# One adaLN weight unit instead of two behind each projection unit, and eight adaLN units together ahead of the output projection, in a two-layer diffusion backbone

## Chip, cores and metric

The kernel runs on one NeuronCore of a Trainium2 chip. The metric is device time in microseconds (us) of one execution. The kernel before took 1763.9 us as the median of three runs (1762.84 to 1764.82). Durations below come from one profiled execution of it.

## Reference, cut to what matters

The program is a backbone of two layers over 256 latent and 256 context tokens of width 1024. The first layer, which the change touches, computes

```
m_x = silu(c) @ w_mod[l] + b_mod[l]          # 6144 columns: six vectors of 1024
m_c = silu(c_ctx) @ w_mod[l] + b_mod[l]
sh1, sc1, g1, sh2, sc2, g2 = split(m, 6)
h   = rmsnorm(x) * (1 + sc1) + sh1           # needs the first two vectors
u   = h @ w_in[l]                            # 2048 columns: rec, gelu, values, gates
...                                          # GLU and 31-tap convolution; gated recurrence, both directions
x   = x + g1 * (concat(lru, conf) @ w_out[l])
f   = rmsnorm(x) * (1 + sc2) + sh2
x   = x + g2 * swiglu(f)
```

The second layer has the same mixer and a top-2-of-8 mixture of experts. All is float32.

## The kernel before, in words

**A list of weight units sets the order.** `weight_units` (L111) writes out the order in which weights are used, and `UNITS` is its result. A unit is 1 MB: ("win", l, i) is 256 columns of the input projection, ("wout", l, i) 256 columns of the output projection, ("ad", 0, q) a quarter of the rows of 1024 columns of the first layer's adaLN matrix `w_mod`. Units ad 0 to 7 give the shift and scale of the first norm, and have tiles of their own (`first_mod`). Ad 8 to 23 give the gate of the mixer and what the feed-forward part needs; the first user of their result is the residual of the output projection. In the text, w0 to w7 are the eight input projection units of the first layer, a8 to a23 its later adaLN units. Before, two a-units stand behind each w-unit: w0, a8, a9, w1, a10, a11, and so on to w7, a22, a23, and then four output projection units (wout 0 to 3).

**Every engine walks the same list in order**, and each has its own queue:

- SyncE (L499 to 508) issues the load of each unit into one of three `raw` tiles. The load of a unit waits until the unit three places ahead of it in the list is through with its tile: for a w- or wout-unit when VectorE has written `w_lo` (`lo_done`), for an a-unit when TensorE has multiplied it (`mm_done`). Loads are issued in the order of the list.
- ScalarE, at the top of its pass for unit u, calls `hi(u + 2)`, which waits for the load and rounds the unit to `w_hi` (L670). It does nothing for an a-unit. After that come, for unit u, the norm (`modulate`, at w0), the recurrence's gate sigmoids, `row_out` (at a11, a15, a19 and a23, it copies four a-units' summed row out of the bank, when the last of the four is multiplied), `decays` of the recurrence, and then the drains of unit u's own projection banks, which wait for TensorE.
- VectorE, at the top of its pass for unit u, calls `lo(u + 2)`, which waits for `w_hi` and writes `w_lo` (L1040). Then come the norm (at w0, with the reciprocal of L1096), `recurrence`, `rec_conv`, `conv_out` (L1168) and the GLU products (`glu_pad`, L1298) with `tap_diags` (L1157), and at the end of the pass `scan_inputs`.
- TensorE multiplies each w-unit in two halves of 24 matmuls (L1600, a float32 product split in three), each a-unit in 8 matmuls (L1704), and at w3, w5, w6 and w7 a gate map of the recurrence behind each half (L1613). Behind w2, w3, w5 and w6 stands one of four 31-tap convolutions (L1630).
- GpSimd's queue carries each pair of GLU rows to a scratch tensor in HBM (`glu_rows`, L626), waits until both have landed, and reads each channel block back four times, shifted, into the one tile `glu_by_taps` (L634). The convolution waits for that tile.

Some work is placed by distance in the list and not by name: `lru_at(u, 1)` puts the sigmoids, decays and `scan_inputs` of a channel block one place behind w3, w5, w6 and w7, `lru_at(u, 2)` puts the recurrence two places behind them, and `conv_outs` empties the bank of a convolution two places behind its w-unit. A convolution waits for `conv_out` of the one before it, as they share a bank.

**Ahead of the output projection** (`mix`), ScalarE calls `hi(wout 2)` and VectorE `lo(wout 2)` before either begins on the product of scan and gelu gate (`h`, L1221), from which TensorE's next large block of matmuls starts. `hi(wout 0)` and `hi(wout 1)` stand at the last two a-units.

Of the kernel before, what the change touches and what calls it, by code (L numbers as in the profile page):

```python
# [110 lines left out]
def weight_units():  # L111

    units = [("ad", 0, q) for q in range(8)]
    for i in range(8):
        units += [("win", 0, i), ("ad", 0, 8 + 2 * i), ("ad", 0, 9 + 2 * i)]
    units += [("wout", 0, i) for i in range(4)]
    ffn, j = [], 0
    for g, n in enumerate(FFN_GROUPS):
        for _ in range(n):
            ffn += [("f1", g, j), ("f3", g, j)]  # L120
            j += 1
        ffn += [("f2", g, i) for i in range(4)]
    for n, unit in enumerate(ffn):
        units.append(unit)

        if n < 16 and n % 2 == 0:
            units.append(("ad", 1, n // 2))
        elif 16 <= n < 32:
            units.append(("ad", 1, n - 8))
    units += [("win", 1, i) for i in range(8)]  # L130
    units += [("wout", 1, i) for i in range(4)]
    return units


UNITS = weight_units()


# [1903 lines left out]
```

How the kernel before makes its waits and increments, by code:

```python
        @block.sync  # L477
# [10 lines left out]
            def zero_slots(u):  # L488
                b = u - AT[("f1", 0, 0)]
                blocks = [(rows, n) for rows in (xs, ys) for n in range(SLOT_ROWS // CAP)]
                if b == 0:
                    sp.wait_ge(sem["memset_done"], 1)
                for rows, n in blocks[2 * b:2 * b + 2] if b >= 0 else ():
                    src = zeros[:, :].unsqueeze(1).to_broadcast([P, D // P, P])
                    inc(sp.dma_start(rows[n * CAP:(n + 1) * CAP, :].rearrange("p (k n) -> p k n", n=P), src), "slots_zero", 16)
            for u, (kind, a, i) in enumerate(UNITS):
                zero_slots(u)
                if u == KD:
                    inc(sp.dma_start(rt[:, :, :], moe_router[0].rearrange("(k p) e -> p k e", p=P)), "router_in", 16)
                    inc(sp.dma_start(iota[:, :], consts[:, K_IOTA:K_IOTA + CAP]), "router_in", 16)
                if u >= KD + RING and UNITS[u - RING][:2] == ("ad", 0):
                    sp.wait_ge(sem["mm_done"], MM[UNITS[u - RING]])
                elif u >= KD + RING:
                    sp.wait_ge(sem["lo_done"], LO[u - RING])
                nk, n_ = unit_k(kind, a), D if (kind, a) == ("ad", 0) else UC
# [2 lines left out]
            def load(b, i, e):  # L510
                kind, c, q = EU[i]
                s, w_ = i % NR, TILE_W[c]
                sp.wait_ge(sem["e_lo"], b * EUNITS + i + 1)
                if kind == "w2":
                    r0 = TILE_0[c] + q * UC
```

## Time and profile before

| | us |
|---|---|
| Median of three runs | 1763.9 |
| The profiled execution, its own time | 1765.08 |
| Its span in the profile | 1763.2 |
| TensorE busy in the span | 1605.9 |
| First input projection and its convolutions, TensorE | about 54 to 214 |
| Start of the first output projection unit, TensorE | 241.65 |

Starts are in us from the beginning of the span. The part in question is the first seventh of the program; the expert part, which is most of the time, begins after 800 us. How to read it: a view groups instructions by line, engine and tile; behind `<-` stands what ended the idle time of the engine. The granted clock is a share of TensorE's full 2.4 GHz.

### The profile page before, as it was taken

To read this page: it belongs to the slowest core of one execution; us is meant where nothing else is said; L and a number is where in the kernel's file an instruction comes from. 1 tells how busy PE (TensorE), PEld (TensorE's weight loads), DVE (VectorE), ACT (ScalarE), POOL (GpSimd) and SP (SyncE) were. 2 spreads that over 40 slices of the span, in tenths; PEclk is the share of its full clock that TensorE was granted. 3 is DMA by queue.
4 is the path that set the end of the run, shared out by engine and by line. 5 is a ranking of instruction groups with operands and counts; after the bars stand their busy time and mean duration, and the time that the engine had idled before them with its cause. 6 is when DMAs were issued, how large, how long until landed. Compare 5 with 4: busy or idle time off the path is not lost.

```text
span 1763.2 us, 21106 instructions
## 1 busy us (share of the span) xinstructions
PE 1605.9 (91%) x8071; PEld 1248.8 (71%) x8071; DVE 1170.8 (66%) x1247; ACT 922.4 (52%) x859; POOL 88.2 (5%) x126
## 2 busy tenths in 40 slices
PE   5799959899999999687779999999999999999994
PEld 3555536788788887564668856578888888888883
DVE  1635455754646566546478955568989888898985
ACT  2425742521222123549357744466777777777773
POOL 4001100010010010010020000000000000000000
PEclk9799979899999999888879999999999999999997
DMA  9365655686345554331079955589999999999996
GB/s 337 117 202 185 195 177 149 182 273 207 120 143 191 191 179 155 92 105 38 1 274 401 356 207 200 202 299 406 409 382 383 382 378 386 367 402 362 393 355 243
DMA packets 223699, 441.97 MB, mean 251 GB/s; under 512 B 10664, under 2 KB 133488, under 8 KB 223632
## 3 DMA queue, kind: packets, MB, share of 16 engines
q1 hardware_dynamic: 218592, 426.71, 67.5%
q0 software_dynamic: 4992, 14.32, 2.9%
q8 instruction: 46, 0.75, 0.2%
q14 instruction: 21, 0.17, 0.0%
q10 hardware_dynamic: 48, 0.01, 0.0%
HBM read 412.76 MB, written 28.25 MB: 250 GB/s over the span
## 4 chain that ended last, share of the span: by engine, by line
PE 52%; issue 34%; ACT 5%; DVE 5%; DMA 2%; SPq 2%; POOL 0%; POOLq 0%; ACTq 0%; DVEq 0%
PE bank L1600 32%; PE bank L1839 4%; PE bank L1907 3%; PE bank L1913 2%; PE bank L1630 2%; PE bank L1951 2%; PE bank L1855 2%; PE bank L1590 1%; PE bank L1944 1%; PE bank L1613 1%; SPq L502 1%; SPq L508 1%; DVE rstd L1096 1%; ACT w_hi L670 1%; PE bank L1695 1%
## 5 line engine op out<-in xcount | busy, mean ns | idle before, releaser
L670 ACT ACTIVATE w_hi<-raw 128x2048 fp32r<-128x2048 f32 (+1 forms) x340 | 617.0, 1829 | 347.2 <-PE bank L1839 78.9
L1425 DVE TENSOR_TENSOR w_lo<-raw,w_hi 128x2048 fp32r<-128x2048 f32 (+2 forms) x282 | 604.4, 2167 | 117.9 <-ACT w_hi L670 117.8
L1600 PE MATMUL bank<-h_hi,w_hi 128*128 128x512 f32 (+1 forms) x736 | 288.0, 391 | 55.8 <-DVE h_lo L1113 37.3
L1600 PE MATMUL bank<-h_hi,w_lo 128*128 128x512 f32 (+1 forms) x736 | 277.9, 378 | 0.0
L1600 PE MATMUL bank<-h_lo,w_hi 128*128 128x512 f32 (+1 forms) x736 | 276.8, 376 | 0.0
L1040 DVE TENSOR_TENSOR w_lo<-raw,w_hi 128x2048 fp32r<-128x2048 f32 (+1 forms) x58 | 130.2, 2251 | 140.9 <-ACT w_hi L670 140.9
L1600 PEld LDWEIGHTS bank<-h_hi,w_hi 128*128 128x128 f32 x736 | 144.3, 196 | 93.1 <-issue 46.0
L1839 PE MATMUL bank<-w_hi,xe_hi 128*128 128x512 f32 (+1 forms) x672 | 200.0, 379 | 7.4 <-DVE xe_lo L1448 7.4
L1839 PE MATMUL bank<-w_hi,xe_lo 128*128 128x512 f32 (+1 forms) x672 | 196.3, 373 | 0.0
L1839 PE MATMUL bank<-w_lo,xe_hi 128*128 128x512 f32 (+1 forms) x672 | 196.2, 373 | 0.0
L1600 PEld LDWEIGHTS bank<-h_lo,w_hi 128*128 128x128 f32 x736 | 144.0, 196 | 27.2 <-issue 3.1
L1600 PEld LDWEIGHTS bank<-h_hi,w_lo 128*128 128x128 f32 x736 | 143.4, 195 | 25.2
L1839 PEld LDWEIGHTS bank<-w_hi,xe_hi 128*128 128x128 f32 x672 | 118.2, 189 | 29.0 <-DVE xe_lo L1448 7.6
L1839 PEld LDWEIGHTS bank<-w_lo,xe_hi 128*128 128x128 f32 x672 | 119.1, 189 | 23.4
L1839 PEld LDWEIGHTS bank<-w_hi,xe_lo 128*128 128x128 f32 x672 | 118.4, 188 | 22.9
L1024 DVE SCALAR_TENSOR_TENSOR mod_sums<-raw,silu_c,mod_sums 128x256 f32<-128x256 f32 x224 | 104.4, 503 | 4.0
L1855 PE MATMUL bank<-w_hi,e_g_hi 128*128 128x512 f32 x308 | 97.8, 398 | 0.0
L1855 PE MATMUL bank<-w_lo,e_g_hi 128*128 128x512 f32 x308 | 95.4, 391 | 0.0
L1855 PE MATMUL bank<-w_hi,e_g_lo 128*128 128x512 f32 x308 | 95.0, 390 | 0.0
L1321 DVE TENSOR_TENSOR g_prod<-silu_out,bank 128x512 f32<-128x512 f32 x22 | 15.1, 687 | 94.1 <-PE bank L1600 94.1
L670 ACT ACTIVATE g_hi<-g_prod 128x512 fp32r<-128x512 f32 x22 | 13.9, 632 | 118.4 <-DVE g_prod L1321 118.4
L1600 PE MATMUL bank<-g_hi,w_hi 128*128 128x512 f32 x176 | 70.2, 399 | 0.0
(267 smaller groups left out, 1835.2 us busy)
## 6 DMA issues: line engine op xcount, KB each, us to landing
raw<-in_moe_w SPq DMA_DIRECT2D x227, 1024.0 KB, 8.1
raw<-in_moe_w SPq DMA_DIRECT2D x56, 768.0 KB, 5.8
raw<-in_w_mod SPq DMA_DIRECT2D x40, 1024.0 KB, 6.1
raw<-in_ffn_w SPq DMA_DIRECT2D x30, 1024.0 KB, 5.3
raw<-in_w_in SPq DMA_DIRECT2D x16, 1024.0 KB, 6.8
x_by_slot<-zeros SPq DMA_DIRECT2D x18, 512.0 KB, 7.8
y_by_slot<-zeros SPq DMA_DIRECT2D x18, 512.0 KB, 7.9
first_mod<-in_w_mod SPq DMA_DIRECT2D x8, 1024.0 KB, 20.1
```

The lines of the kernel that those rows point to most:

```text
L502: inc(sp.dma_start(iota[:, :], consts[:, K_IOTA:K_IOTA + CAP]), "router_in", 16)
L670: return nc.scalar.activation(dst, src, ACT.Copy, scale=scale)
L1024: ins = V.scalar_tensor_tensor(o_, w_, s_, o_, ALU.mult, ALU.add)
L1040: inc(V.tensor_tensor(wl[s][:, 0:n], raw_of(u)[:, 0:n], wh[s][:, 0:n].bitcast(F32), ALU.subtract), "lo_done")
L1425: inc(V.tensor_tensor(wl[s][:, 0:n], raw[i % NR][:, 0:n], wh[s][:, 0:n].bitcast(F32), ALU.subtract), "e_lo")
L1600: last = mm(dst, l_[:, w_], r_[:, k, sel], start=(n == 0), stop=(n == 3 * k_n - 1))
L1630: last = mm(dst, td[:, c_ % 2, q, g, :], src, start=(q == 0), stop=(q == QUADS - 1))
L1839: last = mm(bank[banks[h]][:, 0:n_], l_[:, k, :], r_[:, z * w_ + h * 512:z * w_ + h * 512 + n_], start=(k == 0 and n == 0), stop=(k == KD ...
L1855: last = mm(bank[B_Y[h]][:, :], l_[:, c % 2, b, :], r_[:, z * D + h * 512:z * D + h * 512 + 512], start=(i == E_AT["w2", 0, 0] and z == 0 ...
L1907: mm(bank[b_][:, 0:w_], x_[:, k, :], w1_[:, cols_], start=(k == 0 and n == 0), stop=(k == KD - 1 and n == 2))
L1913: last = mm(bank[B_SIDE][SIDE * h:SIDE * h + SIDE, 0:w_], xside[:, k % 4, half], raw[(i + h) % NR][:, cols_], start=(k == 0), stop=(k == K ...
L1951: out_ = mm(bank[B_Y[h]][:, :], l_[:, c % 2, 2 * q + z, :], r_[:, z * D + h * 512:z * D + h * 512 + 512], start=(first_ and z == 0 and n = ...
```

## The change

The sixteen a-units of the first layer behind the first eight are placed differently in the list. One stands behind each w-unit (a8 behind w0, to a15 behind w7), and a16 to a23 follow behind a15 without a w-unit between them; then come the output projection units. The number of units, their sizes and their computation are the same, and so is all code that walks the list.

```diff
     units = [("ad", 0, q) for q in range(8)]
     for i in range(8):
-        units += [("win", 0, i), ("ad", 0, 8 + 2 * i), ("ad", 0, 9 + 2 * i)]
+        units += [("win", 0, i), ("ad", 0, 8 + i)]
+    units += [("ad", 0, q) for q in range(16, 24)]
     units += [("wout", 0, i) for i in range(4)]
```

## Rows read from the trace of the kernel before

**Rows 1.** The page: the span.
```profile
span 1763.2 us, 21106 instructions
```
**Rows 2.** Who waited for whom, TensorE, 50 to 260 us: us in total, times, longest.
```profile
PE bank L1581 <- ACT mod_rows L670: 11.1, 1, 11.1
...
PE bank L1600 <- DVE w_lo L1040: 7.1, 3, 2.9
```
**Rows 3.** Chain of waits in order of time, 40 to 330 us: start, us, what.
```profile
46.44 3.27 DVE rstd L1096
...
54.13 13.68 PE bank L1600 x48
...
72.60 12.86 PE bank L1600 x48
...
86.47 6.08 DMA glu_rows<-glu_pad
...
92.83 1.67 POOL glu_by_taps L634 x3
94.50 10.17 DMA glu_by_taps<-glu_rows
...
126.64 1.72 PE bank L1613 x4
128.35 7.00 PE bank L1630 x64
...
137.08 11.22 PE bank L1600 x48
...
207.09 5.51 PE bank L1600 x24
```
**Rows 4.** The raw tiles, 20 to 240 us: duration in ns, min/median/max, first and last start.
```profile
L670 ACT ACTIVATE w_hi<-raw x11: 1892/1911/1917, 42.1 to 227.3; 128x2048 fp32r<-128x2048 f32 x11
L1040 DVE TENSOR_TENSOR w_lo<-raw,w_hi x11: 2281/2292/2293, 44.1 to 233.8; 128x2048 fp32r<-128x2048 f32 x11
```
**Rows 5.** The raw tiles on SyncE's queue, 38 to 39.5 us.
```profile
L508 SPq DMA_DIRECT2D raw<-in_w_mod x2: 470/1528/2585, 35.8 to 38.4; - x2
...
DMA to landing us min/median/max: 8.8/8.9/8.9
```
**Rows 6.** The page: issues of a kind, KB each, median us to landing.
```profile
raw<-in_w_in SPq DMA_DIRECT2D x16, 1024.0 KB, 6.8
```
**Rows 7.** The raw tiles on SyncE's queue, 175 to 175.5 us.
```profile
L508 SPq DMA_DIRECT2D raw<-in_w_mod x1: 368/368/368, 175.0 to 175.0; - x1
...
DMA to landing us min/median/max: 9.7/9.7/9.7
```
**Rows 8.** Instructions by line, 50 to 242 us: busy us, mean ns.
```profile
L1157 DVE TENSOR_TENSOR tap_diags<-mask,params_t 128x1024 f32<-128x1024 f32 x4 | 4.9, 1214 | 0.0
L1168 DVE TENSOR_SCALAR conv_out<-bank,params_t 128x512 f32<-128x512 f32 x4 | 3.0, 744 | 0.0
```
**Rows 9.** Stretches: PE, PEld, DVE, ACT, POOL busy, granted clock, DMA share, GB/s.
```profile
74.00:76.00 2.00, 2.00 (x6) 1.51 (x6) 1.66 (x11) 0.00 (x0) 0.00 (x0) 0.50 1.03 403
...
98.00:100.00 2.00, 2.00 (x11) 1.63 (x10) 0.00 (x0) 0.00 (x0) 0.00 (x0) 1.00 1.02 211
```
**Rows 10.** ScalarE in order of time: first and last of six rows of decays.
```profile
217.61 1.28 ACT L776 ACT_TABLE_LOAD   x1
...
223.96 1.15 ACT L788 ACTIVATE root<-root 128x512 f32<-128x512 f32 x2
```
**Rows 11.** DMA issues, 50 to 200 us: KB each, median us to landing.
```profile
glu_rows<-glu_pad POOLq DMA_DIRECT2D x4, 288.0 KB, 2.6
```
**Rows 12.** VectorE in order of time: the recurrence's first row, the mixer's product.
```profile
229.15 1.41 DVE L1203 TENSOR_TENSOR in_gate<-in_gate,root 128x512 f32<-128x512 f32 x2
...
236.03 1.29 DVE L1221 TENSOR_TENSOR h<-scan_sum,gelu_gate 128x512 f32<-128x512 f32 x2
```
**Rows 13.** TensorE in order of time: one adaLN unit after idle time.
```profile
38.78 1.88 PE L1704 MATMUL bank<-first_mod,silu_c_cols 128*32 128x256 f32 x16 [1.79 <-DMA first_mod<-in_w_mod]
```

## The prediction

> **What bounds the kernel now.** The page gives the span [rows 1]; only its first seventh contains what is moved, so everything behind the output projection's start is taken to shift as it stands. Who waited for whom on TensorE, in that part, comes next [rows 2]: three w-units waited for `w_lo`, 7.1 us together, and one wait of 11.1 us stands behind w7. The chain of waits shows why [rows 3]: the end of a w-unit, its drain, rounding, `w_lo`, the next w-unit. `hi(u + 2)` is called only at the first a-unit, behind the drains, so rounding (1.9 us) and `w_lo` (2.3 us) [rows 4] lie after the end of a unit, with two a-units (1.73 us together, between the end of a convolution at 135.35 and w4 at 137.08 [rows 3]) to cover them. A w-unit takes 11.2 us at full clock, 12.86 us where idle time stood ahead of it [rows 3], and the stretch from 74 us has the granted clock at 0.50, the lower level [rows 9]. The gap behind w2 has another cause: the last part of the taps, asked for at 94.5 us, landed at 104.7 us, and the chain runs through that transfer and not through w2 [rows 3]. So the projection is a chain over four queues, and TensorE's work is not all of it.
>
> **What the change does to the queues.** With one a-unit between, w(i+1) is two places behind w(i). ScalarE and VectorE then call `hi` and `lo` of w(i+1) ahead of everything that they do for w(i), its drains included. Its load waits for a-unit 8+(i-1), so it is issued as TensorE starts w(i). Three things follow.
> - Rounding is off the path after a unit: the waits for `w_lo` go.
> - Both queues stand still until that load lands. Queued behind it: GLU products, `conv_out`, the recurrence, and at w0 the whole first norm.
> - `lru_at(u, 2)` and `conv_outs` now mean the next w-unit's pass, behind its `lo`. And a11, which has a `row_out`, stands behind w3: ScalarE's decays of the first channel block wait for that a-unit, which TensorE reaches only after the second convolution.
>
> **The sum, up to the end of w7.** Times are of the changed schedule, in us.
>
> *First norm.* w1 takes a9's place as third of three loads: issued at 38.4, 8.8 to land [rows 5], so 47.2. Rounding and `w_lo` end at 51.4; the norm's reciprocal started at 46.4 before [rows 3]. The norm, and w0 with it, is 5.0 later (3.0 if the load takes the median 6.8 [rows 6]). w0 ended at 67.8, now 72.8; with one a-unit (0.9), w1 starts at 73.7, later than its 72.6 [rows 3], but at full clock. (An a-unit takes 1.88 at the lower clock [rows 13], half that at full.)
>
> *w1 to the first convolution.* w2's load, 6.8, and 4.2 for its rounding: 84.7. Then VectorE: GLU 0.7 (like the other products of its size), taps' diagonals 1.2, GLU 0.7 [rows 8]: 87.3. The write to HBM took 6.1 beside loads [rows 3], with 0.6 of issue around it: 94.0. The read back took 11.8, from the issue at 92.83 to the last landing at 104.67, beside a weight load [rows 3]. At 98 us, with the queues full, 211 GB/s moved, against 403 with weights alone [rows 9]; 1.15 MB at 211 is 5.5. With less beside it I take 8, between 6 and 12: 102.0. w2 itself ends at 97.0, so TensorE idles 5 us, more than ahead of w1, and I charge one period of the lower clock, 12.86 less 11.2, 1.7. Convolution 7.0 [rows 3], clock 1.7, a-unit 0.9: w3 starts at 111.6.
>
> *w3.* w4's load now runs beside the taps of the next block; the first load in that position took 9.7 [rows 7]. 111.6 + 9.7 + 4.2 + `conv_out` 0.7 [rows 8] is 126.2, the same as TensorE's own 11.2 + 2 x 1.7 for the gate maps [rows 3]: 126.2. Convolution and a11: 134.1, where before w4 started at 137.08 [rows 3]. So far 3 us are won.
>
> *w4 and w5.* The decays wait for a11, and take 7.5 [rows 10] after a row copy of 0.4: 142.0. Then w5's rounding and `w_lo`: 146.2, when TensorE has done w4 and a12 (146.2). The recurrence began 6.9 before the mixer's product, with one `w_lo`, 2.2 net, between: 4.7 [rows 12]. With `conv_out`, GLU, diagonals and GLU, 3.3, behind it: 154.2. Write 2.6 [rows 11] and issue 0.6: 157.4; taps, 8 as above: 165.4. TensorE was ready at 146.2 + 14.6 = 160.8: idle 4.6. Convolution, clock, a13: w6 starts at 175.0.
>
> *w6 and w7.* w7's load 9.7, rounding 4.2, recurrence 4.7, `conv_out` 0.7: the last convolution starts at 194.3, TensorE was ready at 189.6. Convolution 7.0, clock 1.7, a14 0.9, w7 14.6: its last gate map ends at 218.5. Before: 207.09 + 5.5 + 1.7 = 214.3 [rows 3]. **This part costs 4.2**: seven a-units fewer and the stalls on `w_lo` bought nothing that the taps and `conv_out` did not take back.
>
> **The eight a-units.** Before, TensorE's 11.1 us wait behind w7 [rows 2] covered ScalarE's decays; the mixer's first product came at 236.0 [rows 12], 21.7 after w7. Now a16 and a17 are loaded by then, but six a-units and wout 0, 1 and 2 are still to be loaded, each waiting for the tile three places ahead, and VectorE's product stands behind `lo(wout 2)`. Nine loads in rounds of three, 8.8 a round [rows 5], are 26.4; ahead of them 1.0 for a15, and about 1 for multiplications between rounds (here at the lower clock); rounding and `w_lo` 4.2. The product comes 32.6 after w7: **this costs 10.9**. At 403 GB/s [rows 9] nine loads are 23.4 with nothing between them, so 28.6 in all is the low end (cost 6.9); 12 a round, about what the taps took beside a load, is the high end (cost 20). Their rate, not ScalarE, is the limit: the decays take 7.5 [rows 10]. What TensorE saves on eight moved units (7 us) is already in the first part; here they are multiplied while loads are awaited.
> The rows show two regimes, one limited by TensorE and one by loads. The Trainium skill (Perfetto Trace Analysis, Optimization Strategy) says that interleaving regimes with different limits can pay. The change separates them; by that rule it loses, and the row of 403 GB/s gives the size.
>
> **Sum:** 4.2 + 10.9 = 15.1. The profiled execution took 1765.1, 2 over its span, so it would take 1780.2; from the median, 1.2 lower, **1779**. The parts' ends: norm -2.0, taps -2 to +4 twice, loads -2.9 to +2.3 at w6 and 0 to +2.3 at w3, last stretch -4 to +9. Together, about +2 to +37; all on one side is unlikely.
>
> **Rivals.**
> 1. *Faster: the look-ahead is worth its face value.* The waits for `w_lo`, 7.1 [rows 2], and for the taps, about 2 (from TensorE's end of w2 to the landing), two periods of low clock (3.4) and eight a-units (6.9) make 19.4; less 5.0 at the norm, the projection ends 14.4 earlier. With 10.9 behind it, -3.5: 1760; with the low end, 6.9, 1756. It needs taps that land before TensorE wants them, and decides if w7 ends by 200, or by 204 with the low end. For it: w1 to w4 are ahead of their old times in my own sum. Against: four queue positions that my sum follows. 6%. The Trainium skill (DMA: Bandwidth & Descriptors, Rules for kernel authors) advises issuing a load early, working, and waiting late. The change starts the rounding early but also waits early.
> 2. *Nothing measurable.* Half of that gain, 7.2, with the low end of the last stretch, 6.9: 1764. 6%.
> 3. *Slower by more than 26.* Both sets of taps land at their upper end (+8), and the block-diagonal loads, which GpSimd issues at the end of w7, slow all rounds to 12 (+9): 15.1 + 17 gives 1796. 8%.
> 4. *The forecast, slower by 3.5 to 26.* 80%.
> If ScalarE's decays and not loads timed the last stretch, the product would come 21.7 after w7 as before, and 1768 would result. It would need the nine loads in half their low end.
>
> **How the numbers follow.** A measurement here can tell 0.2%, 3.5 us. Faster 0.06, within 0.2% 0.06, slower 0.88. The range 1769 to 1790 (+5 to +26) leaves out all three rivals.
>
> **What would show it.** In the changed kernel's waits on TensorE, no wait for `w_lo` at w2 to w7; waits for taps at the first and third convolution of about 5 us, and for `conv_out` at the last; w0 about 5 later; w7 ending near 218; eight a-units strung over some 20 us, each waiting for a load; the mixer's product near 251. It is wrong if w7 ends before 210, if taps land as TensorE asks, or if the product follows w7 by under 28.

## The result and the profile after

The changed kernel took 1788.8 us (median of 4 runs, 1784.9 to 1791.4) against 1764.4 us for the kernel before: a ratio of 1.0133, 95% interval 1.0113 to 1.0153. It is slower by 24 us, inside the range of 1769 to 1790, and 10 us above the point forecast. Its profiled execution, to which all rows below belong, took 1784.9 us, 19.8 us more than the profiled one before. The four runs differ more among themselves (6.5 us) than those of before.

The page of the changed kernel has the same number of instructions and nearly the same busy time of TensorE (1605.9 us before), in a span 20 us longer [rows 1]:

```profile
span 1783.0 us, 21106 instructions
## 1 busy us (share of the span) xinstructions
PE 1612.7 (90%) x8071; PEld 1246.8 (70%) x8071; DVE 1171.0 (66%) x1247; ACT 923.0 (52%) x859; POOL 88.3 (5%) x126
```

Who waited for whom on TensorE, from 50 to 280 us (us in total, times, longest), is the view of [rows 2]:

```profile
PE bank L1601 <- DVE h_lo L1114: 14.4, 1, 14.4
PE bank L1705 <- DMA raw<-in_w_mod: 10.4, 5, 4.2
PE bank L1614 <- ACT rec_gate L769: 7.8, 2, 4.8
PE bank L1582 <- ACT mod_rows L671: 7.2, 1, 7.2
PE bank L1631 <- DMA glu_by_taps<-glu_rows: 3.9, 1, 3.9
PE bank L1631 <- issue: 3.8, 1, 3.8
```

The waits for `w_lo`, 7.1 us before, are gone, as the change intends. Four other kinds stand in their place. The first norm is waited for longer (`h_lo`, 14.4 us, where it was 8.7). Gate maps wait for ScalarE's sigmoids (7.8). Two convolutions wait (3.9 and 3.8). Five of the eight a-units wait for their loads (10.4). The 11.1 us behind w7, which nothing filled before, are still there in part (7.2), now behind the a-units and not in place of them.

The chain of waits of the changed kernel in order of time (start, us, what) is the view of [rows 3]:

```profile
47.22 1.92 ACT w_hi L671
...
51.45 3.27 DVE rstd L1097
...
73.33 5.47 DMA raw<-in_w_in
...
85.69 5.67 DMA glu_rows<-glu_pad
...
93.31 7.14 DMA glu_by_taps<-glu_rows
...
100.58 8.64 PE bank L1631 x64
...
110.14 11.38 DMA raw<-in_w_in
...
128.04 7.00 PE bank L1631 x64
...
166.92 9.60 PE bank L1631 x64
...
177.44 11.67 DMA raw<-in_w_in
...
195.09 3.75 PE bank L1614 x4
...
198.85 7.30 PE bank L1631 x64
...
224.96 9.01 DMA raw<-in_w_mod
...
236.00 6.93 DMA raw<-in_w_mod
...
244.98 8.42 DMA raw<-in_w_out
```

Before, this chain ran mostly through TensorE. Now weight loads are links of it: at 110 and 177 us a load of a w-unit, from its issue to its landing, is on the path, because ScalarE and VectorE wait for it with their own work behind them. Convolutions of 8.6 and 9.6 us (7.0 at full clock) are those that stand behind idle time. From 225 us the chain is load, multiplication, load.

VectorE's rows for the last stretch [rows 12]: three `w_lo`, then the mixer's product.

```profile
252.41 2.29 DVE L1041 TENSOR_TENSOR w_lo<-raw,w_hi 128x2048 fp32r<-128x2048 f32 x1 [16.91 <-ACT w_hi L671]
...
258.27 2.29 DVE L1041 TENSOR_TENSOR w_lo<-raw,w_hi 128x2048 fp32r<-128x2048 f32 x1 [0.62 <-ACT w_hi L671]
260.48 1.28 DVE L1222 TENSOR_TENSOR h<-scan_sum,gelu_gate 128x512 f32<-128x512 f32 x2
```

The product came at 260.5, 24.5 us later than before (236.0). Of this, 7.3 us arose up to the end of w7 (221.6 against 214.3) and 17.1 us behind it (38.8 against 21.7). At the end of the profiled execution 19.8 us were left. TensorE's clock was higher when the output projection began: its first 24 matmuls took 5.75 us, where they had taken 8.31 (granted clock 1.00 from 266 to 272 us, and 0.68 from 242 to 250 us before). The second norm's reciprocal was 22.8 us late (329.98 against 307.14), and about 3 us more came back behind it, most of it in the second layer.

```profile
241.65 8.31 PE bank L1600 x24
266.10 5.75 PE bank L1601 x24
```

The first line is of the kernel before, the second of the changed one, both from the chain of waits.

### The profile page after: what moved, and what is told of

The parts are those of the page before. It is cut to its first block, busy times and chain, and to the rows that moved or that the text cites. A ratio compares the mean times of both kernels' runs of the same rounds, so it can differ in the third digit from the quotient of the medians.

```text
span 1783.0 us, 21106 instructions
## 1 busy us (share of the span) xinstructions
PE 1612.7 (90%) x8071; PEld 1246.8 (70%) x8071; DVE 1171.0 (66%) x1247; ACT 923.0 (52%) x859; POOL 88.3 (5%) x126
## 4 chain that ended last, share of the span: by engine, by line
PE 50%; issue 34%; DMA 5%; ACT 4%; DVE 4%; SPq 2%; POOL 0%; POOLq 0%; ACTq 0%; DVEq 0%
PE bank L1601 29%; PE bank L1840 4%; PE bank L1908 3%; PE bank L1631 2%; PE bank L1914 2%; DMA raw<-in_w_in 2%; PE bank L1952 2%; PE bank L1856 2%; PE bank L1614 1%; PE bank L1591 1%; PE bank L1945 1%; SPq L503 1%; DMA raw<-in_w_mod 1%; SPq L509 1%; DVE rstd L1097 1%
## 5 line engine op out<-in xcount | busy, mean ns | idle before, releaser
L1601 PEld LDWEIGHTS bank<-h_hi,w_lo 128*128 128x128 f32 x736 | 142.5, 194 | 24.5
```

The costliest lines, as they stand in the source:

```text
L1601: last = mm(dst, l_[:, w_], r_[:, k, sel], start=(n == 0), stop=(n == 3 * k_n - 1))
```

## The experiments

Each kernel was profiled once. Two landmarks are read from each profile: the end of w7 (its last gate map) and the start of the mixer's product (L1221 in the kernel before). The "stretch" is the time between them. All medians are set against the kernel before in the same session (1764 to 1765 us).

| | w7 ends | product | stretch | median us | ratio, 95% interval |
|---|---|---|---|---|---|
| before | 214.3 | 236.0 | 21.7 | 1764.4 | |
| changed | 221.6 | 260.5 | 38.8 | 1788.8 | 1.0133 (1.0113 to 1.0153) |
| e1 short loads | 223.1 | 252.6 | 29.5 | 1779.8 | 1.0096 (1.0075 to 1.0117) |
| e2 four at the end | 218.7 | 244.6 | 25.9 | 1772.1 | 1.0039 (1.0027 to 1.0052) |
| e3 empty places | 214.9 | 252.6 | 37.7 | 1782.2 | 1.0089 (1.0066 to 1.0111) |
| e4 spread | 223.2 | 238.7 | 15.5 | 1803.2 | 1.0214 (1.0197 to 1.0231) |
| e5 own work first | 201.4 | 239.2 | 37.8 | 1767.2 | 1.0018 (1.0008 to 1.0027) |
| e6 block-diagonal later | 223.2 | 258.9 | 35.7 | 1784.6 | 1.0112 (1.0095 to 1.0129) |
| e7 two behind w0 | 225.0 | 259.0 | 34.0 | 1787.3 | 1.0134 (1.0117 to 1.0151) |
| e8 before, mid-pass | 212.1 | 233.9 | 21.7 | 1760.8 | 0.9976 (0.9967 to 0.9986) |
| e9 spread by two | 224.6 | 245.0 | 20.5 | 1797.6 | 1.0176 (1.0161 to 1.0192) |
| e10 both | 202.2 | 222.7 | 20.5 | 1773.8 | 1.0050 (1.0036 to 1.0064) |
| e11 product first | 211.8 | 229.0 | 17.2 | 1756.5 | 0.9944 (0.9930 to 0.9958) |

How far a landmark can be trusted is seen where kernels share a part. The changed kernel, e1, e4, e6 and e9 are the same up to w7, and w7 ended at 221.6, 223.1, 223.2, 223.2 and 224.6. The changed kernel, e3 and e5 have the same list behind w7, and their stretches are 38.8, 37.7 and 37.8. So a difference of up to 3 us at w7, or of about 1 us in the stretch, shows nothing by itself.

### e1: what times the last stretch, bytes or order?

```diff
+                if (kind, a) == ("ad", 0) and i >= 16:
+                    dst_, src_ = dst_[:, :, 0:128], src_[:, :, 0:128]
                 sp.dma_start(dst_, src_).then_inc(loaded(u)[0], 16)
```

> Edit: the loads of a16 to a23 bring only 128 of their 1024 columns, an eighth of the bytes; all instructions, waits and places stay (the rest of the adaLN result of these units is left out, stale weights are multiplied). Theory A, the stretch behind w7 is timed by the bytes of the eight loads: wout 0 to 2 are then the only full loads, the mixer's product comes 22 to 26 us after w7 instead of 38.9, and the run is 13 to 17 us faster than the changed kernel, about 1772. Rival B, it is timed by the hand-over in order (load, multiplication, next load, row copies on ScalarE): the stretch stays above 34 us and the run stays within 5 us of the changed kernel, 1784 or more.

The stretch fell from 38.8 to 29.5 us, between the two expectations. The bytes are 9 us of the 17. The run, 1779.8, lies between the two expectations as well. The rest is what rival B named: the chain of this run goes row copy, a-unit, output projection load, with no a-unit's load in it.

```profile
232.66 0.28 ACT mod_rows L674
...
234.68 3.32 PE bank L1708 x32
...
238.02 7.49 DMA raw<-in_w_out
```

wout 1's load goes out at 238.0, when a22, its raw tile's former user, has been multiplied, and wout 2's at 239.2, behind a23. These a-units waited behind a20, and a20 for ScalarE's row copy, which stands behind the decays. Then the loads lie bare: 7.5 us for wout 1, 9.3 for wout 2, whose `w_lo` the product waits for. The stretch says more than the median here, as the router sees other data in this run.

### e2: half as many at the end

```diff
-        units += [("win", 0, i), ("ad", 0, 8 + i)]
-    units += [("ad", 0, q) for q in range(16, 24)]
+        two = i < 4
+        units += [("win", 0, i)] + [("ad", 0, q) for q in ((8 + 2 * i, 9 + 2 * i) if two else (12 + i,))]
+    units += [("ad", 0, q) for q in range(20, 24)]
```

> Edit: two a-units behind w0 to w3 as before, one behind w4 to w7, and four, not eight, ahead of the output projection. Theory A: four loads of about 2.9 us fewer in the last stretch, so the product follows w7 by about 27 us; the first norm is not late; w7 ends between 214 and 218; together about 1770. Rival C, the cost is a fixed one for having any a-units there (ScalarE's rounding of wout 0 called behind the decays): the product still follows w7 by over 34 us and the run is above 1778.

Near what theory A has: w7 ended at 218.7 (0.7 outside its range), the stretch was 25.9 and the run 1772.1. Four a-units fewer took 12.9 us off the stretch, 3.2 us each; rival C's fixed cost is out. The price per unit is not constant: against the kernel before (21.7), the four that are left cost 4.2 us together.

### e3: the old distances, with the eight still at the end

```diff
-        units += [("win", 0, i), ("ad", 0, 8 + i)]
+        units += [("win", 0, i), ("ad", 0, 8 + i), ("pad", 0, i)]
```

The loops over the list skip a "pad", and the ring of raw tiles is counted without it.

> Edit: behind each w-unit's one a-unit stands an empty place in the list (no load, no work), so every distance in the list is that of the kernel before, while the eight a-units stay at the end. Theory A on the projection, that its 7.3 us come from the look-ahead (the first norm behind w1's load, VectorE's and ScalarE's own work behind the next load): the reciprocal of the first norm starts near 46 us, the waits for w_lo come back, w7 ends at 206 to 211 as eight a-units fewer are left, the last stretch stays near 39 us, and the run is about 1774. Rival D, the look-ahead itself helps and something else costs the 7.3 us: w7 ends after 222 and the run is over 1788.

Without the look-ahead w7 ended at 214.9, 6.7 us before the changed kernel, which speaks for the look-ahead as what costs the projection; e5 shows it more clearly. But it did not get to 206 to 211, and the run, 1782.2, is 8 us above the 1774 expected: with seven a-units fewer up to w7 it ended no earlier than in the kernel before. TensorE's waits of this run, 50 to 260 us, say why:

```profile
PE bank L1611 <- DVE w_lo L1051: 13.0, 3, 6.1
PE bank L1717 <- DMA raw<-in_w_mod: 9.6, 5, 4.2
```

The waits for `w_lo` grew from 7.1 to 13.0 us. The a-units that were taken away had been cover for these waits; nearly all of the 6 to 7 us that they take on TensorE was free where they stood.

### e4: the eight behind output projection units

```diff
-    units += [("ad", 0, q) for q in range(16, 24)]
-    units += [("wout", 0, i) for i in range(4)]
+    units += [("wout", 0, 0), ("wout", 0, 1)] + [("ad", 0, q) for q in range(16, 20)]
+    units += [("wout", 0, 2)] + [("ad", 0, q) for q in range(20, 24)] + [("wout", 0, 3)]
```

The gate of the mixer is then taken from its bank ahead of the first residual, and the other three vectors ahead of the second norm.

> Edit: a16 to a19 stand behind wout 1 and a20 to a23 behind wout 2, and the vectors of the second norm are taken from their bank only ahead of that norm. The projection part is that of the changed kernel. Theory A: w7 ends near 221.6, the product follows by about 22 us (243.5), and eight a-units on TensorE, 0.9 us each, are added in the output projection: 1764 + 7.5 + 7 = about 1778, or 1771 if a wait hides them. Rival E, the burst of loads only moves and holds up wout 2 and 3: the run stays above 1784.

The stretch shrank to 15.5 us, which again shows that the eight units made it long. But the second norm came 42 us later than before, and theory A's 1778 was missed by 25 us; rival E, a run above 1784 with wout 2 and 3 held up, holds. The chain of this run:

```profile
266.87 13.92 PE bank L1602 x48
...
284.43 7.18 DMA raw<-in_w_out
291.63 1.92 ACT w_hi L671
293.58 2.30 DVE w_lo L1041
295.92 13.09 PE bank L1602 x48
...
313.10 7.36 DMA raw<-in_w_out
```

wout 2's load waits for a17, three places ahead of it, and TensorE reaches a17 only behind wout 1. So load, rounding and `w_lo` lie bare, and the unit behind them runs at the lower clock at first (13.1 us for 48 matmuls). It happens again at wout 3.

### e5: the same list, own work first

```diff
-                if u + 2 < NU:
+                late = a == 0 and kind == "win" and UNITS[u + 2][0] != "ad"
+                if u + 2 < NU and not late:
                     hi(u + 2)
...
                         if h == 0 and i in LRU_AT:
                             gate_sigmoids(a, LRU_AT[i], 0)
+                        if late and h == 0 and i:
+                            hi(u + 2)
```

VectorE's `lo` is moved in the same way, and at a11 the row copy stands behind the decays.

> Edit: the changed kernel, but ScalarE and VectorE call the rounding and w_lo of the next w-unit between the two halves of w(i), behind the norm at w0 and behind VectorE's recurrence and conv_out, not ahead of them; and at a11 ScalarE does the decays ahead of the row copy. Theory F, the projection part is slow because the engines' own work stands behind a load that has not landed: the first norm's reciprocal starts near 46 us, the waits of TensorE for ScalarE's sigmoids (7.8 us) and ahead of the last convolution go, w7 ends at 200 to 207 instead of 221.6, and the run is 14 to 20 us faster than the changed kernel, 1767 to 1774. Rival G, loads and taps are the limit and the order on the two queues only moves the wait: w7 ends after 215, the run is above 1780.

Theory F holds. w7 ended at 201.4, inside its range, 20 us before the changed kernel and 13 before the kernel before. TensorE's waits for sigmoids are gone, and the norm is back at 8.7 (50 to 260 us):

```profile
PE bank L1717 <- DMA raw<-in_w_mod: 9.2, 5, 3.4
PE bank L1613 <- DVE h_lo L1121: 8.7, 1, 8.7
PE bank L1594 <- ACT mod_rows L671: 6.6, 1, 6.6
```

With no a-unit moved, this takes back 21.6 of 24.4 us. The last stretch, 37.8 us, eats what is left of the gain.

### e6: the block-diagonal loads out of the way

```diff
-                    pool.wait_ge(sem["bd_mm"], 4 * KL)
-                    load_block_diag(1)
                     for j in range(2 * sum(FFN_GROUPS)):
...
+                    pool.wait_ge(sem["bd_mm"], 4 * KL)
+                    load_block_diag(1)
```

> Edit: the changed kernel, with the eight small loads of the second layer's block-diagonal weights issued behind the feed-forward part instead of at the end of w7. In the changed kernel's trace three loads of a-units took 9.0, 11.3 and 10.6 us while these were under way and 6.6 to 6.9 afterwards. Theory H, they slow the eight units' loads: the stretch from w7's end to the mixer's product shortens from 38.9 us to 34 to 36, the run by 3 to 5 us. Rival A, the loads' own bytes and their order are all of it: the stretch stays at 38 or more.

The stretch was 35.7 us, 3.1 shorter, in the range of theory H. The three loads on the path to the product (a20, a23, wout 2) took 8.6, 6.8 and 7.1 us, against 11.3, 6.6 and 7.8 in the changed kernel, 3.2 us less in all. w7 ended 1.6 us later and the run gained 4.1 us in the median, about as much as these kernels' runs scatter, and its profiled execution was 2.5 us slower than the changed kernel's. So the 3 us are shown for the stretch, and not for the whole run.

### e7: the late first norm alone

```diff
-        units += [("win", 0, i), ("ad", 0, 8 + i)]
-    units += [("ad", 0, q) for q in range(16, 24)]
+        units += [("win", 0, i)] + [("ad", 0, q) for q in ((8, 9) if i == 0 else (9 + i,))]
+    units += [("ad", 0, q) for q in range(17, 24)]
```

> Edit: two a-units behind w0, one behind each of the others, seven at the end: w1 is again three places behind w0, the rest is as in the changed kernel. Theory: the first norm is 5 us earlier, but w1 then waits for w_lo and runs at the lower clock again, as in the kernel before (3.0 and 1.8 us), so w1 ends where it did and w7 ends within 2 us of the changed kernel's 221.6; the last stretch is one load, about 3 us, shorter. Run 2 to 4 us below the changed kernel. Rival: the late norm is worth its 5 us to the end, and the run is 7 us or more below the changed kernel.

The norm was 5 us earlier (46.3), w1 waited 2.9 us for `w_lo` again, and w7 ended at 225.0, 3.4 us after the changed kernel's and outside the 2 us allowed, but within 2 us of the 223.1 to 224.6 of the kernels with the changed list. The rival is out: the earlier norm is not worth its 5 us at the end of w7. The stretch was 4.8 us shorter with one a-unit fewer in it (3 expected), and the run, 1787.3, cannot be told from the changed kernel's.

### e8: the look-ahead without its waits, on the old list

```diff
-                if u + 2 < NU:
+                late = kind == "win" and a == 0 and i < 7
+                if u + 2 < NU and not moved(u + 2):
                     hi(u + 2)
...
+                        if late and h == 0 and i:
+                            hi(next_split(u))
```

`next_split(u)` is the next unit that is rounded, here three places on; `moved` says that w1 to w7 are called this way. VectorE's side is the same.

> Edit: the list of the kernel before, with the rounding and w_lo of the next w-unit called between the two halves of w(i) (behind the norm at w0), so the look-ahead that the change brings comes without its waits and without the eight units at the end. Theory F: the three waits for w_lo (7.1 us) and the lower clock behind two of them (3.4 us) go, the taps of the first pair give back 3 to 5 of it as a longer wait ahead of the first convolution, w7 ends 4 to 8 us before 214.3, the last stretch is unchanged, and the run is 4 to 8 us faster than the kernel before, 1756 to 1760. Rival G: the waits come back elsewhere and the run is within 2 us of the kernel before.

It beat the kernel before by 3.4 us (0.9976), and w7 ended 2.2 us earlier: less than theory F expected on both counts, in the right direction, and more in the run than rival G's 2 us. TensorE's waits for `w_lo` were expected to go, and fell from 7.1 to 3.1. Its wait for the first pair's taps rose from 2.0 to 4.2, and a wait of 1.4 us ahead of a convolution is new.

### e9 and e10: two between output projection units

```diff
-    units += [("ad", 0, q) for q in range(16, 24)]
-    units += [("wout", 0, i) for i in range(4)]
+    units += [("ad", 0, 16), ("ad", 0, 17), ("wout", 0, 0), ("wout", 0, 1), ("ad", 0, 18), ("ad", 0, 19)]
+    units += [("wout", 0, 2), ("ad", 0, 20), ("ad", 0, 21), ("wout", 0, 3), ("ad", 0, 22), ("ad", 0, 23)]
```

e10 is e9 with e5's order on ScalarE and VectorE.

> Edit: as in the fourth run the eight a-units leave the place ahead of the output projection, but never more than two stand between two of its units: a16 and a17 behind a15, a18 and a19 behind wout 1, a20 and a21 behind wout 2, a22 and a23 behind wout 3. Theory J, three raw tiles let a load run three places ahead, so four a-units between two weights put the load of the next weight behind the end of the one before it (that cost about 40 us in the fourth run), and two do not: no wait of TensorE for w_lo at wout 2 and 3, the product about 18 us after w7 (240), six a-units of 0.93 us in the output projection, second norm's reciprocal at 316 to 320, run 1773 to 1778. Rival E, a-units between output projection units hurt whatever their number (loads, the bank, the row copies): the second norm starts after 325, run above 1784.

> Edit: the ninth run's list with the order on ScalarE's and VectorE's queues of the fifth run. If the two causes are separate and add, w7 ends near 201.4 as in the fifth run, the product comes 18 to 22 us later (219 to 223), the second norm's reciprocal at 296 to 300, and the run is 7 to 11 us faster than the kernel before, 1753 to 1758. If they share a cause, or TensorE's six a-units and the loads in the output projection take it back, the run is within 3.5 us of the kernel before.

Theory J fell: the run took 1797.6 us and not 1773 to 1778, and the second norm's reciprocal came at 341.8 and not at 316 to 320. Rival E's two numbers hold. Theory J's account of four a-units fits e4's chain, but "two do not" was wrong. SyncE's rows of e9 show the load of wout 3:

```profile
289.49 1.79 SPq L509 DMA_DIRECT2D raw<-in_w_mod  x2
291.33 0.47 SPq L509 DMA_DIRECT2D raw<-in_w_out  x1
```

That load needs no a-unit to be done, but it stands in SyncE's queue behind the loads of a20 and a21, and these wait for a18 and a19, multiplied from 288.4 us on. It landed after 10.2 us, and the unit started at 305.9. Behind that, the second feed-forward load, issued at 323.7 behind loads that wait in the same way, and beside the writes of zeros for the expert part, took until 333.3, with ScalarE's squares of the second norm behind its rounding. The second norm came 34.7 us late. e10 shows that the gains up to the product are separate: its product came at 222.7, 37.8 us before the changed kernel's, where e5 alone gave 21.3 and e9 alone 15.4. That is 13.3 us before the kernel before; but its second norm came 11.7 us after that kernel's, so it lost 25 us in the output projection. The run, 1773.8, missed both of its expectations.

### e11: the same rule in the last stretch

```diff
-                if u + 2 < NU and not moved(u + 2):
+                if u + 2 < NU and not moved(u + 2) and UNITS[u + 2] not in (("wout", 0, 1), ("wout", 0, 2)):
                     lo(u + 2)
...
                     for l, c_ in lru_at(u, 2):
                         recurrence(l, c_)
+                    if u + 2 == AT[("wout", 0, 1)]:
+                        lo(u + 2)
...
                 low(KL - 1, n)
+                if l == 0:
+                    lo(AT[("wout", 0, 2)])
```

ScalarE's `hi` of wout 2 is moved behind its four roundings of the product.

> Edit: the eighth run's kernel, with the same order of work also in the last stretch: VectorE does the recurrence ahead of w_lo of wout 1, and both engines do the mixer's four products ahead of the rounding and w_lo of wout 2. Theory F: two w_lo of 2.3 us leave the path to the product, so it comes 3 to 5 us earlier after w7 than the eighth run's 21.7, TensorE's first half of wout 0 starts earlier by as much, and the run is 6 to 9 us faster than the kernel before, 1755 to 1759. Rival: TensorE still has to wait for wout 1's w_lo or for the norm inside the mixer, and the run equals the eighth run's, within 1.5 us of 1760.8.

The stretch was 17.2 us, 4.5 less than e8's, and the run 1756.5 us, ratio 0.9944 to the kernel before, both as theory F expected. VectorE's rows show the third `w_lo` behind the product:

```profile
226.76 2.29 DVE L1055 TENSOR_TENSOR w_lo<-raw,w_hi 128x2048 fp32r<-128x2048 f32 x1
228.96 1.29 DVE L1236 TENSOR_TENSOR h<-scan_sum,gelu_gate 128x512 f32<-128x512 f32 x2
...
235.58 2.29 DVE L1055 TENSOR_TENSOR w_lo<-raw,w_hi 128x2048 fp32r<-128x2048 f32 x1 [1.11 <-ACT w_hi L678]
```

This is the fastest version of the study, and it keeps the list of the kernel before.

## Why the prediction came out as it did

The direction, the two places of the loss and most of their causes were as forecast; both losses were larger (7.3 and 17.1 us, forecast 4.2 and 10.9). That the rest of the program would shift as it stands was wrong in the other direction: of 24.4 us at the product 19.8 were left at the end. So the profiled execution, 1784.9 against a forecast of 1780.2, came nearer than the parts did, and this is luck. In the order of the steps:

- *First norm.* Reciprocal forecast at 51.4, measured at 51.4. w1 began at 73.3 (73.7).
- *First convolution.* 100.6 (102.0), as w2's load took 5.5 us and not 6.8. The wait for taps and the lower clock behind it are in the profile: 8.6 us for 64 matmuls. The third, 166.9 (165.4), took 9.6 us. The 8 us for taps with nothing beside them held: 159.1 to 166.8.
- *w3's and w6's passes.* These are the terms mis-sized in the first part. The load of the next w-unit beside the taps took 11.4 and 11.7 us, not 9.7. The row used was an a-unit's load; that of a w-unit in the same position was slower by 2 us, twice. Why is open: the rows differ in length, and the load behind it is issued sooner. At w3 the sum also named ScalarE's stand-still, but carried only VectorE's side of it: VectorE had written `conv_out` at 126.4, and the convolution started at 128.0, behind the gate map that had waited for ScalarE's sigmoids, 1.6 us later. At w6 the two sides came within 0.2 us of each other: `conv_out` until 198.7, the gate map until 198.8. There TensorE waited for the sigmoids and not, as forecast, for `conv_out`, but at no further cost. These make the first part 7.3 instead of 4.2.

```profile
125.70 0.75 DVE L1169 TENSOR_SCALAR conv_out<-bank,params_t 128x512 f32<-128x512 f32 x1
...
197.96 0.74 DVE L1169 TENSOR_SCALAR conv_out<-bank,params_t 128x512 f32<-128x512 f32 x1
```

- *"Seven a-units fewer bought nothing".* It was right, and e3 says more: they would have bought nothing even without the look-ahead.
- *The eight a-units.* Forecast 10.9, measured 17.1, inside the ends given. The rounds of loads were sized well: on the path to the product a20, a23 and wout 2 took 11.3, 6.6 and 7.8 us, 25.7 together, where three rounds at 8.8 make 26.4. Part of this is luck: the block-diagonal loads, which the sum had left to a rival, have about 3 us of it, by e6 (22.5). The two terms beside the rounds are the steps that failed. The "1.0 for a15" ahead of them was 4.9: behind w7 (221.6) stood a15, a wait for ScalarE's row copy, a16, a transposition and a17, and a20's load went out at 226.5. The "about 1 for multiplications between rounds" was 4.1: two a-units stand between three rounds, and an a-unit at the lower clock takes 1.9, as [rows 13] had it. "Their rate, not ScalarE, is the limit" holds for a part only: with an eighth of the eight units' bytes, e1 still has 29.5 us against 21.7.

The three loads, issued in the changed kernel at 226.5, 239.9 and 248.5 us:

```profile
raw<-in_w_mod SPq DMA_DIRECT2D x1, 1024.0 KB, 11.3
...
raw<-in_w_mod SPq DMA_DIRECT2D x1, 1024.0 KB, 6.6
...
raw<-in_w_out SPq DMA_DIRECT2D x1, 1024.0 KB, 7.8
```

- *The rivals.* The face value of the look-ahead did not come, but it exists: e5 has it, 13 us at w7, when the engines' own work goes first. What spoke against it in the prediction, the positions in the queues, is what decided. Of the two directions in which the Trainium skill pointed, the one in Perfetto Trace Analysis (Optimization Strategy), that interleaving regimes can pay, agrees with e2's 3.2 us for each a-unit moved back between w-units. e4 and e9, which interleave the same units with the output projection, lost 14 and 9 us more than the changed kernel, so it holds here for one place and not for the other. The advice of the Trainium skill (DMA: Bandwidth & Descriptors, Rules for kernel authors) to wait late agrees with e5, where no unit was moved and work was only called in another order (w7 20 us earlier).

Open: why four runs of the changed kernel spread over 6.5 us. The profiled one is the fastest of them and lost nothing more behind the second norm, and no profile of a run at 1791 exists. So the account above is of 19.8 us, and not of the 24.4 by which the medians differ.

## What to carry to other kernels

When several engines walk one list of work, its distances are waits: before changing a distance, list what stands behind each wait on each queue, and call the early work (rounding, splitting) behind the engine's own due work and not ahead of it. Filler that stands in a wait is nearly free, and taken out of it and put together it costs what its loads take beyond the waits that are there: here 4.2 us for four units of 1 MB, and 12.9 us more for the next four. And a load's place in the issuing queue counts as much as its own condition: it goes out no earlier than the loads ahead of it.

## What the runs showed of the hardware

A 1 MB load of a w-unit, in rows of 1 KB and with one a-unit's load issued 0.4 us behind it, took 5.5 us (at 73.3 us), and 11.4 and 11.7 us where 1.15 MB of taps from another queue were under way as well (at 110.1 and 177.4). The forecast had 9.7 for these two. Eight loads of 64 KB each, the block-diagonal weights, lengthened the 1 MB a-unit loads beside them: a19, a20 and a21 took 9.0, 11.3 and 10.6 us with them, and 6.2, 8.6 and 8.9 us in e6, where they were issued later.
